# Seven block products for eight in the first MLP group as well, in another order, with one low part moved

## The chip, the cores and the metric

The kernel runs on one core of a Trainium2 chip. The metric is the device time of one execution in microseconds (us). The profile comes from one execution of its own; its times count from the first instruction.

## The reference, cut to what matters

One trunk layer runs on 128 context tokens and 1024 latent tokens (1152 columns, `D = 1024` channels): three mixers, a merge, a layer norm, then an MLP with 4096 hidden channels and a second layer norm. The change is in the MLP:

```python
hid = jnp.square(jax.nn.relu((x * (1 + scale2) + shift2) @ w_mlp_in))
x = layer_norm(ALPHA * x + gate2 * (hid @ w_mlp_out), lw["ln2_g"], lw["ln2_b"])
```

## The kernel before

**Number format and price.** Every float32 operand is split into a high and a low part in a reduced format, and each 128x128 by 128x384 block product is three matmuls: high x high, high x low, low x high. ScalarE makes high parts by a copy, VectorE makes low parts of tokens and GpSimd low parts of weights, both by a subtraction.

**Groups.** The 1152 tokens are three bands (b = 0, 1, 2) of 384. The 4096 hidden channels are 8 groups `i` of four tiles `j`. A group first has 12 "in" visits (tile j, band b: 24 matmuls each, line 2899), whose results ScalarE turns into relu (3082) and its square, the high part (3084), and VectorE into the low part (3390 or 3403). Then it has its output products, added into `x1` by VectorE (3440, or 3475 where the group is ordinary). Each visit takes the next of six PSUM banks, so a visit waits until the visit six places before it has been read out.

**Ordinary and fast groups.** Groups 0 and 7 make the output by ordinary products: 24 visits of 12 matmuls, 288 in all. Groups 1 to 6 (`FAST`) split it into four units `v` of two output tiles. In each, band 0 is made by ordinary products (steps 2 and 7, 12 matmuls each, line 2899), and bands 1 and 2, seen as a 2x2 block product, by seven block products in place of eight (steps 0, 1, 3, 4, 5, 6, 8, six matmuls each, line 2952): 66 matmuls to a unit, 264 to a group. The seven need sums of token blocks (`t_raw`, `t_hi`, `t_lo`, semaphores `t_made`, `t_high`, `t_split`) and sums of weight blocks (`s_raw`, `s_hi`, `s_lo`, semaphores `s_made`, `s_high`, `s_split`). The steps run in the order 0 to 8.

**Who makes the sums.** After the visits of band 2, VectorE makes token sums (`evac_fast`), ScalarE waits for them and copies the high parts (3089 for tiles 0 and 1, three copies on 3095 for tiles 2 and 3), and VectorE subtracts (3410, 3424). For each unit GpSimd makes the low part of the weights (2824), then in `sum_blocks` two halves of weight sums, each going to ScalarE (`sum_high`, 3103) and back to GpSimd (2817). For unit 0 the two `sum_high` stand in ScalarE's queue behind the "in" visits (j = 3, b = 0) and (j = 3, b = 1).

**Queues.** Every engine takes its instructions in program order. In `evac_in` ScalarE's order is: relu, square, the high parts of token sums with their wait, `sum_high` with its wait, then `unit_hi` (3056), the high part of the next weight unit, which releases GpSimd's line 2824. At step 0 of a unit ScalarE copies the product into `shared` (3197), a strip of SBUF; steps 3 and 6 add their bank to it in place, and its sums go to `x1`.

**Group 0.** While its "in" visits run, the first layer norm of band 2 is still being finished. ScalarE's queue then also holds 24 `residual` instructions (3140), eight behind each of three "in" visits. The visits of group 0 go by bands for tiles 0 to 2, then tile 3: (0,2), (1,2), (2,2), (3,0), (3,1), (3,2) are its last six (j, b).

Of the kernel before, what the change touches and what calls it, by code (L numbers as in the profile page):

```python
# [7 lines left out]
F32 = mybir.dt.float32  # L8
# [9 lines left out]
KD = D // P  # L18
# [2403 lines left out]
def merge_and_mlp(core, mod, merge):  # L2422
# [6 lines left out]
    with ExitStack() as ctx:  # L2429
# [48 lines left out]
        qs, sd = (yin_mem[:, (KD + 2 + n) * BW:(KD + 3 + n) * BW] for n in range(2))  # L2478
        rl = gt

        FAST = range(1, NHG - 1)
        t_hi, t_lo = ([t_mem[:, 2 * n * BW:2 * (n + 1) * BW] for n in range(c, c + 3)] for c in (0, 3))
        t_raw = [yin_mem[:, 2 * n * BW:2 * (n + 1) * BW] for n in range(3, 6)]
        s_hi = s_mem[:, 0:UW]
        s_lo, s_raw = ([x[:, c:c + UW // 2] for c in (T + BW, 2 * D + 2 * P)] for x in (s_mem, scr))
        y_raw = merge.y_raw[:, :, 1, :]
        shared = asq
        t_made, t_high, t_split, s_made, s_high, s_split, s_chain, copied = (
            sem(n) for n in ("t_made", "t_high", "t_split", "s_made", "s_high", "s_split", "s_chain", "copied"))

# [42 lines left out]
        for i in range(NHG):  # L2533
            u = M0 + UG * i
            pairs = [(j, b) for j in range(HG) for b in range(NB)]
            if i == 0:
                pairs = [(j, b) for b in range(NB) for j in range(3)] + [(3, b) for b in range(NB)]
            VISITS += [("in", i, j, b, u + j) for j, b in pairs]
            if i in FAST:
                VISITS += [("fast", i, step, v, u + HG + v) for v in range(KD // 2) for step in range(9)]  # L2540
                continue
            pairs = [(m, b) for m in range(KD) for b in range(NB)]
            if i == NHG - 1:
                pairs = [(m, b) for b in range(NB) for m in range(KD)]
            VISITS += [("out", i, m, b, u + HG + m // 2) for m, b in pairs]
# [27 lines left out]
            last_in[bank] = n  # L2573

        TAIL = len(VISITS) - NB * KD

        def fast_unit(i, v):

# [80 lines left out]
        with nc.Block() as block:  # L2659
# [120 lines left out]
            @block.gpsimd  # L2780
            def _(pool):
                pool.sem_inc(S.hi_done, 2)
                pool.memset(eps[:], LN_EPS).then_inc(const_done, 1)

                def split(u, par, q, used_at, width=UW):
                    S.split(pool, u, par, q, None, width, (used, used_at + USED0))

                for m in range(1, KD):
                    split(UNIT[LRU] + 2 * m, 0, m, 12 * m - 4)
                    split(UNIT[LRU] + 2 * m + 1, 1, m, 12 * m, 4 * P)  # L2790
                for ph in (GLU, GLA_, S5_):
                    with pool.Fori(0, 4) as i:
                        for j in range(2):

                            extra = 4 if ph == GLU and j == 0 else 0
                            split(UNIT[ph] + 2 * i + j, j, UNIT[ph] // 2 + i, USED[ph] + 16 * i + 8 * j - 8 + extra)
                sp = Chain(pool, s_chain)

                def sum_blocks(u, i, v):

                    q = fast_unit(i, v)
                    x11, x12, x21, x22 = (S.raw[u % 2][:, c * 2 * P:(c + 1) * 2 * P] for c in range(4))
                    for half in range(2):
                        one, two = s_raw[half][:, 0:2 * P], s_raw[half][:, 2 * P:]
                        if q:
                            a, c = divmod(q - 1, KD // 2)
                            pool.wait_ge(vis_mm, AT["fast", FAST[a], (3, 6)[half], c] + 1)
                        else:
                            pool.wait_ge(vis_mm, AT["in", FAST[0], 0, 0] + 1)
                        if half == 0:  # L2810
                            sp(pool.tensor_tensor(one, x21, x22, ALU.add))
                            pool.tensor_tensor(two, one, x11, ALU.subtract).then_inc(s_made, 1)
                        else:
                            sp(pool.tensor_tensor(s_raw[1], S.raw[u % 2][:, 0:UW // 2], S.raw[u % 2][:, UW // 2:], ALU.subtract))  # L2814
                            pool.tensor_tensor(two, one, two, ALU.add).then_inc(s_made, 1)
                        pool.wait_ge(s_high, 2 * q + half + 1)
                        pool.tensor_tensor(s_lo[half], s_raw[half], s_hi[:, half * UW // 2:(half + 1) * UW // 2].bitcast(F32),
                                           ALU.subtract).then_inc(s_split, 1)

                pool.wait_ge(row_used, 2 * NLATE)  # L2820
                pool.memset(ones, 1.0 / D).then_inc(const_done, 1)
                for u in range(U0, END):
                    pool.wait_ge(S.hi_done, u + 1)
                    pool.tensor_tensor(WLO[SLOT[u]], S.raw[u % 2], WHI[SLOT[u]].bitcast(F32),  # L2824
                                       ALU.subtract).then_inc(S.split_done, 1)
                    i, x = divmod(u - M0, UG)
                    if i in FAST and x >= HG:
                        sum_blocks(u, i, x - HG)
                for n in range(TAIL, len(VISITS)):
                    kind, i, m, b, u = VISITS[n]  # L2830
                    if m == KD - 1:
                        continue
                    xs, xk = xsum[:, band_cols(b)], x1[:, m, band_cols(b)]
                    pool.wait_ge(dve_free, FREED[n][1])
                    if m == 1:
                        ins = pool.tensor_tensor(xs, x1[:, 0, band_cols(b)], xk, ALU.add)
                    elif m:
                        pool.wait_ge(tail_sum, (KD - 2) * b + m - 1)
                        ins = pool.tensor_tensor(xs, xs, xk, ALU.add)
                    if m:  # L2840
                        ins.then_inc(tail_sum, 1)

            @block.tensor
            def _(pe):
# [59 lines left out]
                def fast(n):  # L2904
# [32 lines left out]
                    elif x == 4:  # L2937
                        pe.wait_ge(alo_done, EVAC[i, HG - 1, 2])
                        pe.wait_ge(s_split, q + 2)
                        w, r = block_sum(6), tokens(2, 2)  # L2940
                    elif x == 5:
                        w, r = block(2), tokens(2, 1)
                    elif x == 6:
                        pe.wait_ge(t_split, g + 7)
                        w, r = block_sum(4), tokens(0, 2)
                    else:
                        pe.wait_ge(t_split, g + 8)
                        w, r = block(6), sums(2)
# [58 lines left out]
            def _(act):  # L3007
# [163 lines left out]
                    if b and x >= 5:  # L3171
                        high(b - 1, (2 * x - 10, 2 * x - 9))
                first = NB * KD
                for n in range(first, AT["out", 0, 0, 0]):
                    evac_in(n)
                    if n == first:
                        high(1, (6, 7))
# [5 lines left out]
                    if first + 5 <= n < first + 5 + NB:  # L3183
                        for k in range(KD):
                            residual(n - first - 5, k)
                for n in range(AT["out", 0, 0, 0], len(VISITS)):
                    kind, i, x, b, u = VISITS[n]
                    if kind == "in":
                        evac_in(n)
# [1 line left out]
                    if kind == "fast" and x == 0:  # L3191
                        act.wait_ge(vis_mm, n + 1)
                        if b:
                            act.wait_ge(dve_free, FREED[AT["fast", i, 7, b - 1]][1])
                        else:
                            act.wait_ge(alo_done, EVAC[i, HG - 1, 2])
                        act.activation(shared, core.bank[BANK[n]][:, 0:BW], ACT.Copy).then_inc(copied, 1)
# [21 lines left out]
            def _(dve):  # L3219
# [174 lines left out]
                def evac_fast(i, j, b, r):  # L3394
# [2 lines left out]
                    hi, lo = yhi[:, KD + j, band_cols(b)].bitcast(F32), ylo[:, KD + j, band_cols(b)]  # L3397
                    t1, t2, t4 = (pair(t, kk) for t in t_raw)
                    t3 = y_raw[:, KD + kk, band_cols(2)]
                    if b == 1:  # L3400
                        own = t1 if j < 2 else t4
                        st(dve.tensor_tensor(own, r, r, ALU.mult))
# [9 lines left out]
                    else:  # L3412
# [6 lines left out]
                        dve.wait_ge(t_made, q + 2)  # L3419
                        highs = pair(t_hi[1], kk), yhi[:, KD + kk, band_cols(2)], pair(t_hi[2], kk)  # L3420
                        lows = pair(t_lo[1], kk), ylo[:, KD + kk, band_cols(2)], pair(t_lo[2], kk)
                        for x, t in enumerate((t2, t3, t4)):
                            dve.wait_ge(t_high, q + x)
                            dve.tensor_tensor(lows[x], t, highs[x].bitcast(F32), ALU.subtract).then_inc(t_split, 1)
                            if x == 0:
                                dve.tensor_tensor(lo, asq, hi, ALU.subtract).then_inc(alo_done, 1)
                        dve.wait_ge(t_split, q + 2)
                        dve.wait_ge(alo_done, EVAC[i, j, b])

                def evac_step(n):  # L3430

# [2 lines left out]
                    dve.wait_ge(vis_mm, n + 1)  # L3434
                    dve.wait_ge(dve_free, FREED[n + (x == 0)][1] - 1)
                    st.sync()

                    def add(src, r, b, c=1, c0=0, c1=BW):
                        m, cols = 2 * v + r, slice(b * BW + c0, b * BW + c1)
# [11 lines left out]
                        dve.wait_ge(dve_free, FREED[n][1])  # L3451
                        st.mark(add(shared, 0, 2))
                    elif x == 6:
                        dve.tensor_tensor(shared, shared, bank, ALU.add).then_inc(dve_free, 1)
                        dve.wait_ge(dve_free, FREED[n][1])
                        st.mark(add(shared, 1, 2))
                        st.mark(add(shared, 1, 1))
                    elif x in (2, 7):
                        r = x // 7
                        st.mark(add(bank, r, 0, 0, 0, TC))  # L3460
# [8 lines left out]
                def evac_out(n):  # L3469
                    kind, i, m, b, u = VISITS[n]  # L3470
                    dve.wait_ge(vis_mm, n + 1)
                    if n == AT["out", 0, 0, 0]:
                        dve.wait_ge(xa_done, NB * KD)
                    for c, c0, c1 in parts(b):
                        ins = dve.scalar_tensor_tensor(x1[:, m, c0:c1], core.bank[BANK[n]][:, c0 - b * BW:c1 - b * BW],
                                                       mod[:, 5 * KD + m, c:c + 1], x1[:, m, c0:c1], ALU.mult, ALU.add)
# [40 lines left out]
                for n in range(first + 4, len(VISITS)):  # L3517
# [3 lines left out]
                        continue  # L3521
                    if kind == "fast":
                        evac_step(n)
                        continue
                    evac_out(n)
                    if i == NHG - 1 and b:
# [170 lines left out]
```

## Time and profile before

| what | value |
|---|---|
| time, median of 3 runs (lowest to highest) | 2894.27 us (2890.03 to 2895.19) |
| the profiled execution: time, span from first to last instruction | 2894.54 us, 2892.7 us |
| busy in the span: TensorE, VectorE, ScalarE, GpSimd | 95%, 69%, 41%, 38% |
| granted TensorE clock, mean of the span | 0.984 of full |

Busy time alone doesn't say what an engine is worth: TensorE is busy for nearly the whole span, so the time is the work it has to do and the places where it stands.

### The profile page before, as it was taken

To read this page: it belongs to the slowest core of one execution; us is meant where nothing else is said; L and a number is where in the kernel's file an instruction comes from. 1 tells how busy PE (TensorE), PEld (TensorE's weight loads), DVE (VectorE), ACT (ScalarE), POOL (GpSimd) and SP (SyncE) were. 2 spreads that over 40 slices of the span, in tenths; PEclk is the share of its full clock that TensorE was granted. 3 is DMA by queue.
4 is the path that set the end of the run, shared out by engine and by line. 5 is a ranking of instruction groups with operands and counts; after the bars stand their busy time and mean duration, and the time that the engine had idled before them with its cause. 6 is when DMAs were issued, how large, how long until landed. Compare 5 with 4: busy or idle time off the path is not lost. (4 is left out here: it accounts for less than half of the span.)

```text
span 2892.7 us, 42067 instructions
## 1 busy us (share of the span) xinstructions
PE 2741.6 (95%) x16600; PEld 2692.4 (93%) x16600; DVE 1989.3 (69%) x2708; ACT 1199.5 (41%) x1837; POOL 1099.6 (38%) x772
## 2 busy tenths in 40 slices
PE   6999998899999998999999999999999999999996
PEld 6999997899999997999999999999899999999995
DVE  7678886455444899999953667777735577567646
ACT  2698996343544322444440311014633323322324
POOL 1344444111111265666623433333124355335523
PEclk9999999999999999999999999999999999999998
DMA  6121211101111454444473445333111111111111
GB/s 233 45 68 53 69 61 57 37 25 52 51 35 36 116 196 132 133 129 125 118 250 112 144 169 207 132 132 113 37 46 36 44 52 42 38 47 44 37 52 66
DMA packets 112932, 258.27 MB, mean 89 GB/s; under 512 B 22512, under 2 KB 56304, under 8 KB 112496
## 3 DMA queue, kind: packets, MB, share of 16 engines
q1 hardware_dynamic: 104544, 222.74, 24.2%
q10 hardware_dynamic: 8208, 33.10, 3.1%
q8 instruction: 117, 1.92, 0.3%
q14 instruction: 63, 0.52, 0.1%
HBM read 199.40 MB, written 56.37 MB: 88 GB/s over the span
## 5 line engine op out<-in xcount | busy, mean ns | idle before, releaser
L187 POOL TENSOR_TENSOR w_lo<-w_raw,w_hi 128x256 fp32r<-128x256 f32 x296 | 348.5, 1207 | 698.5 <-ACT w_hi L239 471.0
L2899 PE MATMUL bank<-mrg_y,w_hi 128*128 128x384 f32 x2352 | 601.8, 336 | 7.1 <-DVE x L3440 3.4
L2864 PE MATMUL bank<-mrg_y,w_hi 128*128 128x384 f32 x1728 | 441.8, 336 | 10.5 <-DVE x L3265 6.6
L2899 PEld LDWEIGHTS bank<-mrg_y,w_hi 128*128 128x128 f32 x2352 | 425.1, 188 | 13.5 <-DVE x L3440 4.6
L2899 PE MATMUL bank<-mrg_y,w_lo 128*128 128x384 f32 x1176 | 393.5, 335 | 0.0
L2824 POOL TENSOR_TENSOR w_lo<-w_raw,w_hi 128x1024 fp32r<-128x1024 f32 x69 | 169.9, 2463 | 469.4 <-ACT w_hi L3056 469.4
L2864 PEld LDWEIGHTS bank<-mrg_y,w_hi 128*128 128x128 f32 x1728 | 314.1, 189 | 11.8 <-POOL w_lo L231 8.4
L2864 PE MATMUL bank<-mrg_y,w_lo 128*128 128x384 f32 x864 | 290.0, 336 | 0.0
L1917 PE MATMUL bank<-hhi,w_hi 128*128 128x384 f32 x744 | 257.7, 346 | 6.6 <-ACT gate L2053 6.6
L1917 PE MATMUL bank<-hhi,w_lo 128*128 128x384 f32 x744 | 251.1, 338 | 0.0
L1917 PE MATMUL bank<-hlo,w_hi 128*128 128x384 f32 x744 | 250.9, 337 | 0.0
L477 PE MATMUL bank<-hhi,w_hi 128*128 128x384 f32 x648 | 219.5, 339 | 13.8 <-DVE hlo L817 10.1
L2899 PEld LDWEIGHTS bank<-mrg_y,w_lo 128*128 128x128 f32 x1176 | 221.3, 188 | 0.0
L477 PE MATMUL bank<-hlo,w_hi 128*128 128x384 f32 x648 | 219.0, 338 | 0.0
L477 PE MATMUL bank<-hhi,w_lo 128*128 128x384 f32 x648 | 218.9, 338 | 0.0
L228 POOL TENSOR_TENSOR w_hi<-w_raw,zero 128x1024 fp32r<-128x1024 f32 (+1 forms) x38 | 72.0, 1896 | 274.0 <-PE bank L2864 264.5
L2864 PEld LDWEIGHTS bank<-mrg_y,w_lo 128*128 128x128 f32 x864 | 163.4, 189 | 0.0
L1917 PEld LDWEIGHTS bank<-hhi,w_hi 128*128 128x128 f32 x744 | 141.7, 190 | 13.6 <-issue 13.0
L1917 PEld LDWEIGHTS bank<-hlo,w_hi 128*128 128x128 f32 x744 | 141.6, 190 | 0.0
L1917 PEld LDWEIGHTS bank<-hhi,w_lo 128*128 128x128 f32 x744 | 141.2, 190 | 0.0
L477 PEld LDWEIGHTS bank<-hhi,w_hi 128*128 128x128 f32 x648 | 123.5, 191 | 14.2 <-DVE hlo L817 10.2
L2648 ACT ACTIVATE mrg_y<-yin 128x1152 fp32r<-128x1152 f32 x28 | 41.0, 1482 | 209.7 <-PE bank L2864 194.5
(495 smaller groups left out, 6607.7 us busy)
## 6 DMA issues: line engine op xcount, KB each, us to landing
w_raw<-in_mlp_units SPq DMA_DIRECT2D x64, 512.0 KB, 3.6
w_raw<-in_s_units SPq DMA_DIRECT2D x32, 512.0 KB, 4.5
mrg_scr<-in_w_ada_rows SPq DMA_DIRECT2D x32, 512.0 KB, 3.7
mid_gates<-gate ACTq DMA_DIRECT2D x24, 576.0 KB, 3.7
gt<-mid_gates SPq DMA_DIRECT2D x24, 576.0 KB, 3.9
w_raw<-in_gla_units SPq DMA_DIRECT2D x25, 512.0 KB, 3.7
w_raw<-in_lru_units SPq DMA_DIRECT2D x24, 512.0 KB, 3.7
x<-in_x_t SPq DMA_DIRECT2D x16, 576.0 KB, 9.9
```

What stands on the lines that cost most here:

```text
L187: ins = pool.tensor_tensor(lo[:, part], raw[:, part], hi[:, part].bitcast(F32), ALU.subtract)
L228: pool.tensor_tensor(self.hi[par][:, w], self.raw[par][:, w], self.core.zero.to_broadcast([P, width]), ALU.add).then_inc(self.hi_done, 1)
L477: mm = pe.matmul(out, wts[u % 2][:, w], r[:, k, cols], start=(k == 0 and n == 0), stop=(k == KD - 1 and n == 2))
L1917: mm = pe.matmul(out, wts[par][:, w], r[:, k, cols], start=(k == 0 and x == 0), stop=(k == KD - 1 and x == 2))
L2648: act.activation(dst, src, ACT.Copy).then_inc(hi_f, 1)
L2824: pool.tensor_tensor(WLO[SLOT[u]], S.raw[u % 2], WHI[SLOT[u]].bitcast(F32), ALU.subtract).then_inc(S.split_done, 1)
L2864: mm = pe.matmul(out, wt[par][:, w], r[:, slot, cols], start=(k == 0 and n == 0), stop=(k == len(order) - 1 and n == 2))
L2899: mm = pe.matmul(out, wt[SLOT[u]][:, w], r[:, k, band_cols(b)], start=(k == first and y == 0), stop=(k == last and y == 2))
```

## The change

Group 0 becomes fast (`FAST = range(NHG - 1)`). The steps of a unit run in another order: 0, 1, 2, 7, 5, 3, 4, 6, 8 in the first unit of a group, 0, 2, 5, 1, 3, 4, 6, 7, 8 in the others. The low part of one token sum (step 8's, tile 3) is no longer made with the others but after the sums of step 1 (`last_low`). Step 6 writes its sum to a PSUM bank (`closing`) and no longer back to `shared`, so that the next unit's copy waits for step 6 and not for step 7. GpSimd's low part of unit 1's weights waits for seven of the eight token sums' low parts. For group 0 a token square that would lie on memory still in use by the layer norm goes to `closing`.

```diff
-        FAST = range(1, NHG - 1)
+        FAST = range(NHG - 1)
+        FIRST_STEPS, STEPS = (0, 1, 2, 7, 5, 3, 4, 6, 8), (0, 2, 5, 1, 3, 4, 6, 7, 8)
...
-        shared = asq
+        shared, closing = asq, core.bank[6][:, 0:BW]
...
-                VISITS += [("fast", i, step, v, u + HG + v) for v in range(KD // 2) for step in range(9)]
+                VISITS += [("fast", i, step, v, u + HG + v) for v in range(KD // 2) for step in (STEPS if v else FIRST_STEPS)]
...
-                            pool.wait_ge(vis_mm, AT["in", FAST[0], 0, 0] + 1)
+                            pool.wait_ge(vis_mm, AT["in", FAST[0], HG - 1, 0] + 1)
...
                 for u in range(U0, END):
+                    i, x = divmod(u - M0, UG)
                     pool.wait_ge(S.hi_done, u + 1)
+                    if i in FAST and x == HG + 1:
+                        pool.wait_ge(t_split, 8 * (i - FAST[0]) + 7)
                     pool.tensor_tensor(WLO[SLOT[u]], S.raw[u % 2], WHI[SLOT[u]].bitcast(F32),
...
                     elif x == 5:
+                        pe.wait_ge(alo_done, EVAC[i, HG - 1, 1])
                         w, r = block(2), tokens(2, 1)
...
                         if b:
-                            act.wait_ge(dve_free, FREED[AT["fast", i, 7, b - 1]][1])
+                            act.wait_ge(dve_free, FREED[AT["fast", i, 6, b - 1]][1])
...
+                    if i == 0 and j == 0:
+                        t1 = closing
+                    elif i == 0:
+                        dve.wait_ge(lo_done, NB * KD)
...
-                        for x, t in enumerate((t2, t3, t4)):
+                        for x, t in enumerate((t2, t3, t4)[:5 - j]):
...
-                        dve.wait_ge(t_split, q + 2)
+                        dve.wait_ge(t_split, q + 4 - j)
                         dve.wait_ge(alo_done, EVAC[i, j, b])
+
+                def last_low(i):
+
+                    g = 8 * (i - FAST[0])
+                    dve.wait_ge(t_high, g + 8)
+                    dve.tensor_tensor(pair(t_lo[2], 1), pair(t_raw[2], 1), pair(t_hi[2], 1).bitcast(F32),
+                                      ALU.subtract).then_inc(t_split, 1)
+                    dve.wait_ge(t_split, g + 8)
...
                     elif x == 6:
-                        dve.tensor_tensor(shared, shared, bank, ALU.add).then_inc(dve_free, 1)
+                        dve.tensor_tensor(closing, shared, bank, ALU.add).then_inc(dve_free, 1)
                         dve.wait_ge(dve_free, FREED[n][1])
-                        st.mark(add(shared, 1, 2))
-                        st.mark(add(shared, 1, 1))
+                        st.mark(add(closing, 1, 2))
+                        st.mark(add(closing, 1, 1))
...
                     if kind == "fast":
                         evac_step(n)
+                        if b == 0 and x == 1:
+                            last_low(i)
                         continue
```

The rest of the diff moves the wait for `xa_done` to group 0's first step and replaces the loop bound `AT["out", 0, 0, 0]` by `OUT0`.

## Rows read from the trace of the kernel before

**Rows 1.** Chain that ended last: start, us, what; the lines with their number of instructions.

```profile
2363.34 37.45 PE bank L2899 x216
...
2717.59 5.99 PE bank L2952 x24
```

**Rows 2.** TensorE's waits from 1940 us on: total us, times, longest us.

```profile
PE bank L2952 <- DVE t_mem L3424: 13.5, 6, 2.2
...
PE bank L2899 <- DVE x L3440: 3.4, 4, 0.9
```

**Rows 3.** Timeline of TensorE: start, us, instruction; in brackets the idle time before and its releaser.

```profile
2101.59 0.61 PE L2899 MATMUL bank<-mrg_y,w_hi 128*128 128x384 f32 x2 [1.31 <-POOL w_lo L2824]
...
2214.07 0.51 PE L2952 MATMUL bank<-mrg_y,w_hi 128*128 128x384 f32 x2
...
2313.80 0.51 PE L2952 MATMUL bank<-mrg_y,w_hi 128*128 128x384 f32 x2
...
2320.36 1.28 PE L2952 MATMUL bank<-t_mem,s_mem 128*128 128x384 f32 x6 [2.24 <-DVE t_mem L3424]
...
2325.64 0.61 PE L2899 MATMUL bank<-mrg_y,w_hi 128*128 128x384 f32 x2 [0.87 <-DVE x L3440]
...
2328.86 0.33 PE L2952 MATMUL bank<-mrg_y,w_hi 128*128 128x384 f32 x1
```

**Rows 4.** Timeline of VectorE in group 2, at its first unit.

```profile
2320.61 0.55 DVE L3424 TENSOR_TENSOR mrg_y<-mrg_y_raw,mrg_y 128x384 fp32r<-128x384 f32 x1
2321.07 0.55 DVE L3424 TENSOR_TENSOR t_mem<-yin,t_mem 128x384 fp32r<-128x384 f32 x1
2321.66 2.64 DVE L3440 SCALAR_TENSOR_TENSOR x<-mrg_scr,mod,x 128x384 f32<-128x384 f32 x1
2324.44 1.98 DVE L3440 SCALAR_TENSOR_TENSOR x<-bank,mod,x 128x384 f32<-128x384 f32 x4
...
2333.11 2.24 DVE L3440 SCALAR_TENSOR_TENSOR x<-mrg_scr,mod,x 128x384 f32<-128x384 f32 x1
```

**Rows 5.** Timeline of ScalarE in group 2: visit (2,2), `sum_high` twice, unit 1's `unit_hi`, the copy.

```profile
2301.51 0.49 ACT L3082 ACTIVATE gt<-bank 128x384 f32<-128x384 f32 x1 [3.11 <-PE bank L2899]
...
2305.23 1.04 ACT L3056 ACTIVATE w_hi<-w_raw 128x1024 fp32r<-128x1024 f32 x1
...
2311.07 0.63 ACT L3103 ACTIVATE s_mem<-mrg_scr 128x512 fp32r<-128x512 f32 x1 [3.87 <-POOL mrg_scr L2812]
...
2315.68 0.63 ACT L3103 ACTIVATE s_mem<-mrg_scr 128x512 fp32r<-128x512 f32 x1 [3.03 <-POOL mrg_scr L2815]
...
2320.09 1.05 ACT L3056 ACTIVATE w_hi<-w_raw 128x1024 fp32r<-128x1024 f32 x1
2321.04 0.47 ACT L3197 ACTIVATE mrg_scr<-bank 128x384 f32<-128x384 f32 x1
```

**Rows 6.** Timeline of GpSimd in group 2: the low parts of units 0, 1 and 2.

```profile
2306.35 2.67 POOL L2824 TENSOR_TENSOR w_lo<-w_raw,w_hi 128x1024 fp32r<-128x1024 f32 x1 [10.91 <-ACT w_hi L3056]
...
2321.22 2.67 POOL L2824 TENSOR_TENSOR w_lo<-w_raw,w_hi 128x1024 fp32r<-128x1024 f32 x1 [3.53 <-ACT w_hi L3056]
...
2332.55 2.39 POOL L2824 TENSOR_TENSOR w_lo<-w_raw,w_hi 128x1024 fp32r<-128x1024 f32 x1
```

**Rows 7.** Timeline of ScalarE in group 0: visit (1,2), its `unit_hi`, visit (2,2).

```profile
2103.79 0.47 ACT L3082 ACTIVATE gt<-bank 128x384 f32<-128x384 f32 x1
...
2104.73 1.05 ACT L3056 ACTIVATE w_hi<-w_raw 128x1024 fp32r<-128x1024 f32 x1
...
2110.49 0.48 ACT L3082 ACTIVATE gt<-bank 128x384 f32<-128x384 f32 x1
```

**Rows 8.** Timeline of ScalarE in group 3: visit (1,2) and the `unit_hi` behind it.

```profile
2388.34 0.49 ACT L3082 ACTIVATE gt<-bank 128x384 f32<-128x384 f32 x1 [3.11 <-PE bank L2899]
...
2391.23 1.05 ACT L3056 ACTIVATE w_hi<-w_raw 128x1024 fp32r<-128x1024 f32 x1
```

**Rows 9.** Windows: stretch, length, busy us (instructions) of PE, PEld, DVE, ACT, POOL; granted clock, DMA.

```profile
2720.00:2724.00 4.00, 4.00 (x18) 4.00 (x18) 3.69 (x6) 0.63 (x1) 3.18 (x4) 0.69 0.00 0
```

More of the change, by code:

```diff
@@ L2575, in merge_and_mlp @@
         TAIL = len(VISITS) - NB * KD
+        OUT0 = NB * KD + HG * NB
         def fast_unit(i, v):
@@ L2822, in _ @@
                 for u in range(U0, END):
+                    i, x = divmod(u - M0, UG)
                     pool.wait_ge(S.hi_done, u + 1)
+                    if i in FAST and x == HG + 1:
+                        pool.wait_ge(t_split, 8 * (i - FAST[0]) + 7)
                     pool.tensor_tensor(WLO[SLOT[u]], S.raw[u % 2], WHI[SLOT[u]].bitcast(F32),
                                        ALU.subtract).then_inc(S.split_done, 1)
-                    i, x = divmod(u - M0, UG)
                     if i in FAST and x >= HG:
@@ L3173, in _ @@
                 first = NB * KD
-                for n in range(first, AT["out", 0, 0, 0]):
+                for n in range(first, OUT0):
                     evac_in(n)
@@ L3185, in _ @@
                             residual(n - first - 5, k)
-                for n in range(AT["out", 0, 0, 0], len(VISITS)):
+                for n in range(OUT0, len(VISITS)):
                     kind, i, x, b, u = VISITS[n]
@@ L3436, in evac_step @@
                     st.sync()
+                    if n == OUT0:
+                        dve.wait_ge(xa_done, NB * KD)
                     def add(src, r, b, c=1, c0=0, c1=BW):
@@ L3471, in evac_out @@
                     dve.wait_ge(vis_mm, n + 1)
-                    if n == AT["out", 0, 0, 0]:
-                        dve.wait_ge(xa_done, NB * KD)
                     for c, c0, c1 in parts(b):
```

## The prediction

> **What bounds the kernel now.** I read the page first: TensorE is busy for 95% of the span, so what counts is its number of matmuls and the places where it stands. The chain of waits gives the price of a matmul: 216 in a row take 37.45 us, 0.1734 us each [rows 1]. A unit of 66 is then 11.44 us, a fast group's output (264) 45.77 us, an ordinary one's (288) 49.93 us. Next I read TensorE's waits over the MLP. Two kinds come back in the fast groups: the token sum of step 3, 13.5 us in six waits, and a bank that VectorE hasn't yet read out, 3.4 us in four [rows 2]. The timeline shows both in the first unit of group 2: step 0 starts at 2313.80, step 3 only at 2320.36 after 2.24 us idle, step 7 at 2325.64 after 0.87 us idle, and unit 1 at 2328.86 [rows 3]. That is 15.06 us for 11.44 us of work, 3.6 us lost; later units stand nowhere.
>
> Then I read the other engines around these places. Step 7 waits for step 1's bank. VectorE frees it late because the add before it, of step 0's product, takes 2.64 us, where the four behind it take 1.98 us together [rows 4]. That add reads two strips of SBUF, and GpSimd's low part of unit 1's weights, also from SBUF, runs from 2321.22 to 2323.89 [rows 6]; the add ends 0.4 us behind it. Two units later it is the same: the add of 2333.11 takes 2.24 us [rows 4], under a low part that starts at 2332.55 [rows 6].
>
> **The new order in groups 1 to 6.** I place the new steps on group 2's times. Steps 0, 1, 2, 7, 5 run without a pause from 2313.80 and end at 2321.08; step 3's sum has been there since 2320.36 [rows 3], so its wait of 2.24 us is gone. Step 4 ends at 2323.16. The eighth visit of the unit, now step 6, needs the sixth before it, step 1's bank, as step 7 did. What is late next is therefore this bank: the stall moves two steps on.
>
> When is it free? The first add needs ScalarE's copy, which starts at 2321.04 behind `unit_hi` and takes 0.47 us [rows 5]; the change touches neither. The low part of unit 1 now waits for the seventh token low part, which ends at 2320.61 + 0.55 = 2321.16 [rows 4], before the 2321.22 at which it starts today [rows 6]. So GpSimd is still first and the add still waits. What falls away is the eighth token low part at 2321.07 [rows 4], which overlaps the start of the weights' low part: that takes 2.67 us there and 2.39 us without such a neighbour [rows 6], so the bank may come 0.28 us earlier. Step 6 starts between 2325.36 and 2325.64. Then step 8 needs step 2's bank. After step 1's adds VectorE has `last_low`, 0.55 us [rows 4], some 0.1 us for waiting on its own result (my estimate from the small pauses between 2321.07 + 0.55, 2321.66 and 2324.44), and the two adds of step 2: of the four in 1.98 us the first two are done 1.2 us in, when TensorE starts at 2325.64 [rows 3, 4], so these two take 0.8 us. Step 8 thus starts 1.45 us after step 6 instead of 1.04, and unit 1 starts 2.49 us after step 6. Today it starts 3.22 us after step 7 [rows 3]. The gain is 0.73 us, or 1.01 us with the 0.28; I take 0.9 because the overlap is seen in the row. Six groups: -5.4 us (-4.4 to -6.1).
>
> In later units step 7 waits for step 2's bank of its own unit. On group 2's times that is 2333.11 + 2.24 + 0.8 = 2336.15 [rows 4] against a start at 2327.96 + 48 x 0.1734 = 2336.28: just hidden. If it is not, a group pays some tenths; bound 0 to 0.3, I take 0. Step 6's sums from PSUM, the copy released by step 6 and the explicit wait of step 5 cost nothing: they lie on VectorE and ScalarE behind a TensorE that is still at work, and step 5's tokens are made before step 3's.
>
> **Group 0.** It saves 24 matmuls, 4.16 us. But its weight sums come late, because ScalarE's queue is full. Where token sums follow a visit, ScalarE stands for VectorE and copies: from visit (1,2)'s relu to the next `unit_hi` it takes 2391.23 - 2388.34 = 2.89 us [rows 8], in group 0 today 2104.73 - 2103.79 = 0.94 us [rows 7]. So visits (0,2) and (1,2) each push the queue by 1.95 us, and `residual` and all that follows is already back to back there. The relu of (2,2) moves from 2110.49 [rows 7] to 2114.39. Its three copies make 2305.23 - 2301.51 = 3.72 us [rows 5], so (3,0) is read at 2118.11, and the first `sum_high` behind it runs at 2119.05. What it needs is there: unit 0's `unit_hi` goes from 2104.73 to 2108.63, the low part starts 1.13 us after it (2321.22 - 2320.09) and the first sum is made 2311.07 - 2306.35 = 4.72 us later [rows 5, 6], at 2114.48. The second `sum_high` follows 2315.68 - 2311.07 = 4.61 us after the first [rows 5], at 2123.66. From there the way to unit 1 is that of group 2: 2328.86 - 2315.68 = 13.18 us [rows 3, 5], less the 0.9. Unit 1 starts at 2135.94, and three units end at 2170.27. Today group 0 ends at 2214.07 - 49.93 = 2164.14, 288 matmuls before group 1's step 0 [rows 3]. Group 0 becomes 6.1 us longer, not 4.16 shorter. On the way TensorE's tile 3, which already waits for GpSimd at 2101.59 [rows 3], waits 1.95 us more, and step 1 stands some 4 us for its weight sum; both lie inside the 6.1, since ScalarE's chain ends later than they do.
>
> **The clock.** In group 6 the 24 matmuls from step 3 to step 6 take 5.99 us in place of 4.16 [rows 1], at a granted clock of 0.69 in 2720 to 2724 [rows 9], that is partly at 1.2 GHz, after the same pause of 2.24 us. Two of six groups show no bank wait (four waits in [rows 2]): there the slow matmuls filled it, and it cost about 0.6 us each (5.99 against 5.28 from 2320.36 to 2325.64, less the drain of the last matmul). In the new order the pause (2.2 us) stands in front of steps 6 and 8; little waiting is left behind it to hide slow matmuls. Each such event costs 1.7 less the 0.4 us wait of step 8, 1.3 us. If two of seven groups have one, that is +2.6 - 1.2 = +1.4 us.
>
> **Sum.** 2894.54 (the profiled execution, 0.27 above the median) - 5.4 + 6.1 + 1.4 = 2896.6; against the median 2896.4. I say 2896.5: no change that can be told, since about 0.2% (5.8 us) is what a measurement of this kernel tells from none.
>
> **Rivals.**
> A, faster: VectorE's first add starts ahead of GpSimd's low part. Today it is 0.44 us behind (2321.66 and 2321.22 [rows 4, 6]); the copy would have to end before 2321.16. Step 6 then starts at about 2323.4, but `last_low`, from two SBUF strips, now stands behind the low part until 2324.6, and step 8 starts near 2326.0: 0.9 us more in each of seven groups, no slow clock: 2894.5 + 6.1 - 0.9 - 6 x 1.8 - 1.2 = 2887.7. Against it: nothing in the diff moves the copy. The Trainium skill (SBUF — State Buffer, "Who interferes with whom") says that a VectorE instruction with two SBUF inputs and a GpSimd instruction that reads SBUF exclude each other, and that the first to issue keeps the ports to its end. By that rule the order at the start decides everything here, and a copy half a microsecond earlier would give 2887.7 in place of 2896.5; the trace agrees with the blocking.
>
> B, group 0's sums are in time after all: then group 0 behaves like the others, 4.16 saved against 11.44 + 2.7 for its first unit, about 1.5 us shorter instead of 6.1 longer: 2889.0. It needs ScalarE not to stand at (0,2), (1,2), (2,2), which the rows speak against.
>
> C, slower: the pause before step 6 lowers the clock in every fast group. From five of seven on it decides: -5.4 + 6.1 - 1.2 + 5 x 1.3 = +6.0; with seven 2894.5 + 8.6 = 2903.1. For it: the pause is the same 2.2 us, with 0.4 us more right behind. Against it: today two of six. The Trainium skill (TensorE: Matmul & The Clock Gate, "What's actually happening") says that the slow clock is the default and that only activity releases it, so that pauses are paid for again afterwards; by that rule any gap between matmuls is a candidate and C's 2903.1 is what it would give at worst, while the trace shows it in a third of the groups.
>
> That the change doesn't do what it says, seven products for eight without a gain, is the forecast itself for group 0.
>
> **Chances.** The forecast 0.62 (2893.4 with no slow clock and 1.01 per group, to 2900.3 with four slow groups and 0.73); A 0.10; B 0.10; C 0.18. Faster by over 0.2%: A, and a little of B and of the forecast, 0.13. Slower: most of C and the forecast's upper edge, 0.19. Within: 0.68. The range leaves out A and the upper half of C: 2889 to 2902.5.
>
> **What would show it.** Right: no wait of step 3 in groups 1 to 6, a wait of some 2 us before step 6 released by VectorE's 3440, one of 0.4 us before step 8; first adds still 2.2 to 2.6 us; unit 0 of group 0 some 19 to 22 us long, with a pause behind step 0 that ends at `s_mem`; group distances near 98.4 us where the clock holds. Wrong: first adds of 0.6 us, no pause in group 0, or a granted clock well under 1 in the first units of most groups.

## The result

| | time before | time after | ratio, 95% interval |
|---|---|---|---|
| median (lowest to highest), 20 runs each | 2892.86 us (2889.24 to 2895.35) | 2897.32 us (2892.09 to 2899.90) | 1.0014 (1.0008 to 1.0021) |

The change made the kernel 4.5 us slower, within 0.2%. The profiled execution after took 2897.65 us (span 2895.9), 3.1 us more than the one before. But in the first layer norm the changed kernel's execution is the earlier one by 3.0 us: its third variance, a fixed point of the program, starts at 2076.58 before and at 2073.54 after. Two executions of one and the same kernel (runs 5 and 10 below) are 2.4 us apart there, so I put this down to chance and compare the stretch from there to the start of group 7's "in" visits. The two lines are from TensorE's timeline and from the chain that ended last, of the kernel before:

```profile
2076.58 0.91 PE L2974 MATMUL bank<-yin,mrg_scr 128*128 128x384 f32 x2 [1.11 <-DVE yin L3355]
...
2761.02 49.94 PE bank L2899 x288
```

and of the kernel after, with the starts of groups 1 to 6 between them:

```profile
2073.54 0.91 PE L2979 MATMUL bank<-yin,mrg_scr 128*128 128x384 f32 x2 [1.10 <-DVE yin L3360]
...
2168.97 37.45 PE bank L2903 x216
...
2268.64 37.45 PE bank L2903 x216
...
2368.27 37.45 PE bank L2903 x216
...
2466.62 37.45 PE bank L2903 x216
...
2566.27 37.45 PE bank L2903 x216
...
2664.59 37.45 PE bank L2903 x216
...
2764.25 49.93 PE bank L2903 x288
```

The stretch grew from 684.44 to 690.71 us, by 6.3. Group 0's part (to the start of group 1) went from 87.7 us to 95.4: +7.7. (Before, group 1 starts 288 matmuls, 49.93 us, ahead of the 2214.07 of [rows 3], at 2164.14; the chain dates each start 0.16 us later than the timeline.) Groups 1 to 6 went from 596.7 to 595.3: -1.4. Their distances after are of two kinds, 98.35 us twice and 99.65 four times. Before they were 99.3 (four of six) and 99.75 (twice).

TensorE's waits over the same stretch, after, answer to [rows 2]; the token sum of step 3 is gone from the list:

```profile
PE bank L2957 <- DVE x L3459: 14.7, 7, 2.1
PE bank L2903 <- POOL w_lo L2829: 3.7, 2, 3.2
PE bank L2957 <- POOL s_mem L2819: 2.5, 1, 2.5
```

In their place stand seven waits of 2.1 us for a bank that VectorE holds, one in each fast group. TensorE's timeline shows group 0's pauses, then step 6 in group 2 (slow matmuls behind it) and in group 3 (full clock); it answers to [rows 3]:

```profile
2100.41 0.62 PE L2903 MATMUL bank<-mrg_y,w_hi 128*128 128x384 f32 x2 [3.18 <-POOL w_lo L2829]
...
2118.29 2.09 PE L2957 MATMUL bank<-t_mem,s_mem 128*128 128x384 f32 x6 [2.51 <-POOL s_mem L2819]
...
2130.49 1.32 PE L2957 MATMUL bank<-mrg_y,s_mem 128*128 128x384 f32 x6 [2.07 <-DVE x L3459]
...
2330.03 2.24 PE L2957 MATMUL bank<-mrg_y,s_mem 128*128 128x384 f32 x6 [2.11 <-DVE x L3459]
2332.07 0.84 PE L2957 MATMUL bank<-t_mem,w_hi 128*128 128x384 f32 x2
...
2429.66 1.34 PE L2957 MATMUL bank<-mrg_y,s_mem 128*128 128x384 f32 x6 [2.11 <-DVE x L3459]
...
2432.14 0.51 PE L2957 MATMUL bank<-mrg_y,w_hi 128*128 128x384 f32 x2
```

Why the bank is late is seen on VectorE and GpSimd in group 2 (as [rows 4] and [rows 6]): the add from `shared` begins 0.34 us behind the start of GpSimd's low part and ends 0.4 us behind its end. So do the first adds of all 28 fast units: wherever in a low part they begin, they end 0.41 to 0.42 us behind its end.

```profile
2326.25 2.45 DVE L3459 SCALAR_TENSOR_TENSOR x<-mrg_scr,mod,x 128x384 f32<-128x384 f32 x1 [0.49 <-ACT mrg_scr L3202]
2328.83 1.14 DVE L3459 SCALAR_TENSOR_TENSOR x<-bank,mod,x 128x384 f32<-128x384 f32 x2
```

```profile
2325.91 2.38 POOL L2829 TENSOR_TENSOR w_lo<-w_raw,w_hi 128x1024 fp32r<-128x1024 f32 x1 [3.62 <-DVE mrg_y L3433]
```

Windows of 4 us that begin 1.6 to 2.4 us ahead of step 6, in groups 1 to 5 (the column before the last two is the granted clock), show where the clock fell: in groups 1, 2 and 4.

```profile
2228.00:2232.00 4.00, 1.89 (x9) 1.53 (x8) 3.74 (x8) 0.63 (x1) 3.18 (x4) 0.89 0.00 0
2328.00:2332.00 4.00, 1.97 (x6) 1.97 (x7) 3.74 (x8) 0.63 (x1) 3.18 (x4) 0.76 0.00 0
2428.00:2432.00 4.00, 2.34 (x12) 2.05 (x13) 3.65 (x9) 0.63 (x1) 3.18 (x4) 1.00 0.01 2
2526.00:2530.00 4.00, 1.98 (x6) 1.98 (x7) 3.74 (x8) 0.63 (x1) 3.18 (x4) 0.76 0.00 0
2626.00:2630.00 4.00, 2.35 (x12) 2.04 (x13) 3.65 (x9) 0.63 (x1) 3.18 (x4) 1.00 0.00 0
```

What a fall of the clock costs is seen on the chain, in the 18 matmuls from step 6 to step 0 of unit 1, in group 0 and in group 3:

```profile
2130.49 5.20 PE bank L2957 x18
...
2429.66 3.68 PE bank L2957 x18
```

ScalarE in group 0, from the relu of (2,2) to the second `sum_high` (as [rows 7]):

```profile
2111.22 0.47 ACT L3087 ACTIVATE gt<-bank 128x384 f32<-128x384 f32 x1
...
2115.83 0.61 ACT L3108 ACTIVATE s_mem<-mrg_scr 128x512 fp32r<-128x512 f32 x1
...
2120.73 0.63 ACT L3108 ACTIVATE s_mem<-mrg_scr 128x512 fp32r<-128x512 f32 x1 [3.36 <-POOL mrg_scr L2817]
```

With the 3.04 us added by which this execution is ahead, these are 2114.26, 2118.87 and 2123.77; forecast were 2114.39, 2119.05 and 2123.66.

### The profile page after: what moved, and what is told of

The parts are those of the page before. It is cut to its first block and busy times, and to the rows that moved or that the text cites. A ratio compares the mean times of both kernels' runs of the same rounds, so it can differ in the third digit from the quotient of the medians.

```text
span 2895.9 us, 42226 instructions
## 1 busy us (share of the span) xinstructions
PE 2742.1 (95%) x16576; PEld 2692.4 (93%) x16576; DVE 2016.9 (70%) x2750; ACT 1207.0 (42%) x1857; POOL 1115.2 (39%) x796
## 5 line engine op out<-in xcount | busy, mean ns | idle before, releaser
L2903 PE MATMUL bank<-mrg_y,w_hi 128*128 128x384 f32 x2224 | 570.7, 337 | 5.4 <-POOL w_lo L2829 4.0
L2868 PE MATMUL bank<-mrg_y,w_hi 128*128 128x384 f32 x1728 | 440.5, 335 | 10.2 <-DVE x L3270 6.9
L2903 PEld LDWEIGHTS bank<-mrg_y,w_hi 128*128 128x128 f32 x2224 | 404.0, 189 | 10.3 <-POOL w_lo L2829 4.9
L2903 PE MATMUL bank<-mrg_y,w_lo 128*128 128x384 f32 x1112 | 373.1, 335 | 0.0
L2868 PEld LDWEIGHTS bank<-mrg_y,w_hi 128*128 128x128 f32 x1728 | 312.6, 188 | 11.9 <-POOL w_lo L231 10.1
L2868 PE MATMUL bank<-mrg_y,w_lo 128*128 128x384 f32 x864 | 289.2, 335 | 0.0
L2903 PEld LDWEIGHTS bank<-mrg_y,w_lo 128*128 128x128 f32 x1112 | 209.9, 189 | 0.0
L3459 DVE SCALAR_TENSOR_TENSOR x<-bank,mod,x 128x384 f32<-128x384 f32 (+2 forms) x308 | 157.5, 542 | 19.8 <-DVE x L3459 0.5
L2868 PEld LDWEIGHTS bank<-mrg_y,w_lo 128*128 128x128 f32 x864 | 162.7, 188 | 0.0
L477 PEld LDWEIGHTS bank<-hhi,w_hi 128*128 128x128 f32 x648 | 123.5, 191 | 14.2 <-DVE hlo L817 10.2
```

Of the source, the lines that this page charges most:

```text
L477: mm = pe.matmul(out, wts[u % 2][:, w], r[:, k, cols], start=(k == 0 and n == 0), stop=(k == KD - 1 and n == 2))
L2868: mm = pe.matmul(out, wt[par][:, w], r[:, slot, cols], start=(k == 0 and n == 0), stop=(k == len(order) - 1 and n == 2))
L2903: mm = pe.matmul(out, wt[SLOT[u]][:, w], r[:, k, band_cols(b)], start=(k == first and y == 0), stop=(k == last and y == 2))
L3459: return dve.scalar_tensor_tensor(x1[:, m, cols], src[:, c0:c1], mod[:, 5 * KD + m, c:c + 1], x1[:, m, cols], ALU.mult, ALU.add)
```

## The experiments

Edits are to the changed kernel unless said otherwise. "Stretch" is the one defined above, from the one profile of each kernel; the early part of the program, which varies by some us from execution to execution, is not in it. Each ratio is to runs of the kernel before made together with that kernel's (medians 2891.93 to 2893.22).

| kernel | time, us | ratio to before, 95% interval | stretch, us (to before) |
|---|---|---|---|
| before | 2892.86 | | 684.4 |
| the change | 2897.32 | 1.0014 (1.0008 to 1.0021) | 690.7 (+6.3) |
| 1 group 0 ordinary | 2888.86 | 0.9987 (0.9978 to 0.9996) | 680.3 (-4.2) |
| 2 old order | 2899.61 | 1.0023 (1.0014 to 1.0032) | 690.7 (+6.3) |
| 3 first add from PSUM | 2878.89 | 0.9955 (0.9942 to 0.9969) | 671.3 (-13.2) |
| 4 no residual (work left out) | 2885.93 | 0.9976 (0.9967 to 0.9985) | 676.2 (-8.2) |
| 5 = 1 + 3 | 2875.79 | 0.9938 (0.9924 to 0.9951) | 666.9 (-17.6) |
| 6 = 3, residual on VectorE | 2879.81 | 0.9957 (0.9943 to 0.9970) | 670.4 (-14.0) |
| 7 no wait on GpSimd | 2894.49, one run | | 687.2 (+2.8) |
| 8 low parts together | 2895.80, one run | | 687.6 (+3.1) |
| 9 = 3, residual late | 2873.58 | 0.9941 (0.9927 to 0.9954) | 666.7 (-17.7) |
| 10 = 5 again | 2877.40 | 0.9947 (0.9933 to 0.9960) | 666.9 (-17.6) |
| 11 = 9, residual in a gap | 2872.96 | 0.9929 (0.9916 to 0.9943) | 664.6 (-19.8) |
| 12 = 5 with the old order | 2888.36 | 0.9985 (0.9976 to 0.9994) | 682.8 (-1.7) |

**1. Group 0 as before, the rest of the change kept.**

```diff
-        FAST = range(NHG - 1)
+        FAST = range(1, NHG - 1)
```

> Group 0 keeps its ordinary output; order, last_low, closing and the wait on GpSimd stay in groups 1 to 6. My theory (group 0 pays 6 to 8 us for its late weight sums; a fast group gains 1.0 us where the clock holds and loses 0.3 us where it falls behind the pause): 1 to 5 us faster than before, 5 to 8 us faster than the changed kernel. Rival (group 0 is harmless, the new order is what costs): as slow as the changed kernel, 4 us above before.

The time fell below before by 0.13%, and by 8.5 us (median) below the change, a little more than expected. The stretch is 10.4 us shorter: group 0's 7.7, and the rest because two of groups 1 to 6 ran slow in this profile and four in that of the change. My theory holds: seven products for eight in group 0 is the part that costs.

**2. The old order, group 0 fast.**

```diff
-        FIRST_STEPS, STEPS = (0, 1, 2, 7, 5, 3, 4, 6, 8), (0, 2, 5, 1, 3, 4, 6, 7, 8)
+        FIRST_STEPS = STEPS = tuple(range(9))
```

> The changed kernel with steps 0 to 8 in their old order in every unit, group 0 fast. My theory (the order saves 1.0 us a group where the clock holds): the 2.2 us wait of step 3 and the wait of step 7 for its bank are back, group 0 as late as in the changed kernel; 6 to 9 us above before, 2 to 5 above the changed kernel. Rival (the order is worth nothing, because the slow clock eats it): equal to the changed kernel within 1.5 us.

TensorE's waits over the stretch; the first and the last of these lines are the old ones back, seven and five times:

```profile
PE bank L2957 <- DVE t_mem L3433: 15.7, 7, 2.2
PE bank L2957 <- POOL s_mem L2819: 4.1, 1, 4.1
...
PE bank L2903 <- DVE x L3459: 3.3, 5, 0.7
```

The median is 2.3 us above the change, at the lower edge of what I expected, and the stretch of the one profile is equal. The waits are as my theory has them; the time does not part it from the rival, because in this profile one group of six ran slow behind its pause and in that of the change four. By itself the new order is worth little while the first add blocks.

**3. The first add from PSUM.** The copy waits for that add, and `last_low` comes after step 2's adds.

```diff
-                        dve.wait_ge(copied, fast_unit(i, v) + 1)
-                        st.mark(add(shared, 0, 1))
+                        add(bank, 0, 1).then_inc(added, 1)
+                        dve.wait_ge(added, fast_unit(i, v) + 1)
...
+                        act.wait_ge(added, fast_unit(i, b) + 1)
                         act.activation(shared, core.bank[BANK[n]][:, 0:BW], ACT.Copy).then_inc(copied, 1)
```

> The changed kernel, but VectorE's first add of a unit reads step 0's product from its PSUM bank, ScalarE's copy to shared waits for that add, and last_low comes after step 2's adds. My theory (the pause before step 6 is the first add, with two SBUF operands, standing behind GpSimd's low part): the add takes 0.6 us, the pause of 2.1 us goes, some 0.3 us may stand before steps 4 and 8, and with the pause the slow clock goes; 1.9 us in each of seven groups and 1.3 us in about five: 16 to 22 us faster than the changed kernel, 12 to 18 below before. Rival (VectorE's later adds or the wait put on GpSimd hold the bank): the pause stays within 0.5 us and the time is that of the changed kernel.

18.4 us faster than the change. The wait for the bank is gone and waits of 0.2 us for the copy are left:

```profile
PE bank L2903 <- POOL w_lo L2829: 3.6, 2, 3.2
PE bank L2957 <- POOL s_mem L2819: 2.5, 1, 2.5
...
PE bank L2957 <- ACT mrg_scr L3203: 1.2, 6, 0.2
```

The pause before step 6 was this add behind GpSimd's low part. The add now also begins earlier, because it no longer waits for the copy, but that is not what shortens it: in the change itself 20 adds of this size from PSUM begin while such a low part runs, and take 0.61 to 0.62 us each, against 0.97 to 2.70 (median 2.46) for the 28 from `shared`. **5.** With group 0 ordinary as well:

> Group 0 ordinary and the first add read from PSUM, both edits above in one. My theory: the two gains add up, 15 to 21 us below before and 2 to 7 us faster than with group 0 fast. Rival (once the pause is gone, fast group 0 pays for itself): slower than the run with group 0 fast and the add from PSUM.

Both gains are there, 17 us below before (against 3, 4.4 us of stretch; the intervals of the times overlap). Its VectorE and GpSimd in group 2 show five adds from PSUM in 2.63 us while the low part runs, and then `last_low`, from SBUF, behind the low part's end and in 1.06 us, where the token low parts before it took 0.55:

```profile
2320.91 2.63 DVE L3460 SCALAR_TENSOR_TENSOR x<-bank,mod,x 128x384 f32<-128x384 f32 x5
2323.45 1.06 DVE L3444 TENSOR_TENSOR t_mem<-yin,t_mem 128x384 fp32r<-128x384 f32 x1
```

```profile
2321.02 2.39 POOL L2829 TENSOR_TENSOR w_lo<-w_raw,w_hi 128x1024 fp32r<-128x1024 f32 x1 [3.62 <-DVE mrg_y L3434]
```

The Trainium skill (SBUF — State Buffer, "Who interferes with whom") says that a VectorE instruction with at most one SBUF input, outside the two-port modes, doesn't contend with GpSimd. The adds from PSUM agree: 0.5 us each beside the low part, against 2.45 us for the one from `shared`.

**12. The add from PSUM with the old order** (`STEPS` as in 2, group 0 ordinary).

> Group 0 ordinary, steps 0 to 8 in the old order, the first add read from PSUM. My theory (the old order waits for the token sums of step 3 whatever the bank does): step 3 waits 2.2 us in each of six groups, step 7 no longer for its bank; 0.9 us a group is all that the add brings here, 2 to 7 us below before, 11 us or more slower than with the new order. Rival (the first add was the whole cost and the order brings nothing): as fast as group 0 ordinary with the new order, 16 us below before.

Step 3 waits as before, with no bank behind it:

```profile
PE bank L2957 <- DVE t_mem L3434: 13.5, 6, 2.2
```

So of the 17.6 us of stretch that 5 gains, the order alone brings 4.2 (run 1), the add alone 1.7 (this run), and the two together the other 11.7. Either one leaves a pause of 2 us; only with both is there none. Much of the 11.7 is the clock behind these pauses. Where it held, a group takes 99.30 us in before, 98.35 in run 1, 98.16 in this run and 96.54 in run 5: what only the two together bring is 0.67 us of work a group, 4 us in six. The rest are groups that ran slow: two in the profile of run 1, four in this one, none in run 5.

**4. No residual.** Left out: the 24 `residual` instructions (line 3140 of the kernel before).

```diff
-                    act.activation(xk, xk, ACT.Identity, scale=ga[:, k:k + 1], bias=ba[:, k:k + 1]).then_inc(xa_done, 1)
+                    act.sem_inc(xa_done, 1)
```

> The changed kernel without the 24 residual instructions (x1 is then left without the scale and shift of the first layer norm; only their counts are raised). My theory (ScalarE's full queue makes group 0's weight sums late): the pause behind step 0 of group 0 goes, its unit 0 takes about 14.5 us as in the others, 6 to 9 us faster than the changed kernel, 2 to 5 below before. Rival (the weight sums are late because GpSimd or the token sums of group 0 are): less than 2 us faster.

11 us faster than the change, 2 more than expected (two slow groups fewer in its profile are 2.6 us of the 14.5 in the stretch). In group 0 the pause behind step 0 is gone and step 6's is 1.18 us:

```profile
2123.47 1.31 PE L2957 MATMUL bank<-mrg_y,s_mem 128*128 128x384 f32 x6 [1.18 <-DVE x L3459]
```

ScalarE's queue is what makes the weight sums of group 0 late.

**6. Sixteen of them on VectorE instead** (`dve.tensor_scalar`, 2, 4, 8 and 2 behind the visits (0,2), (1,2), (2,2), (3,0)), with the first add from PSUM.

> The first add read from PSUM, group 0 fast, and the 16 residual instructions of bands 1 and 2 on VectorE, between its evacuations of group 0's last in visits, in place of ScalarE. My theory: ScalarE reads visit (3,0) of group 0 some 9 us earlier, the pause at step 1 goes, group 0 gains its 4.16 us: 5 to 8 us faster than the run with only the add from PSUM, 1 to 5 us faster than the one with group 0 ordinary, 19 to 23 below before. Rival (group 0 can't be made to pay; VectorE, now full, is late with the token sums): not faster than group 0 ordinary.

The rival was right: no faster than 3, slower than 5. ScalarE is early now, but waits for VectorE's token sums, and TensorE waits 4.19 us at step 2 for the low part of (3,0), which VectorE makes behind eight residuals:

```profile
2121.24 0.98 PE L2903 MATMUL bank<-mrg_y,w_hi 128*128 128x384 f32 x2 [4.19 <-DVE mrg_y L3397]
```

```profile
2099.41 2.95 DVE L3511 TENSOR_SCALAR x<-x,mrg_scr 128x384 f32<-128x384 f32 x2
...
2113.39 6.64 DVE L3511 TENSOR_SCALAR x<-x,mrg_scr 128x384 f32<-128x384 f32 x8
...
2121.13 0.87 DVE L3511 TENSOR_SCALAR x<-x,mrg_scr 128x384 f32<-128x384 f32 x2
```

**9. Residuals later, on ScalarE.** A unit's adds touch only its own two output tiles, so units 2 and 3 need theirs later; first add from PSUM.

```diff
-                        for k in range(KD):
+                        for k in range(KD // 2):
                             residual(n - first - 5, k)
...
+                    if i == 0 and x == 8 and b < 2:
+                        for k in (2 * b + 4, 2 * b + 5):
+                            for band in range(NB):
+                                residual(band, k)
```

> The first add read from PSUM, group 0 fast, all residual instructions on ScalarE again, but in the in visits of group 0 only those of the four output tiles of units 0 and 1; those of units 2 and 3 stand behind ScalarE's last work for units 0 and 1, and VectorE's first add of a unit waits for what its unit needs. My theory (ScalarE's queue in front of the weight sums is what makes group 0 late): the queue is 7 us shorter, visit (3,0) is read some 7 us earlier, the pause before step 1 goes, the pause before tile 3 shrinks below 1.5 us, unit 0 of group 0 is as long as in the other groups; 4 to 7 us faster than the run with only the add from PSUM, 1 to 4 us faster than group 0 ordinary. Rival (group 0 is late anyway, as with the residual on VectorE): not faster than group 0 ordinary.

5.3 us faster than 3 (medians); against 5 the intervals overlap, and the stretches are equal. The pause at step 1 is gone, and one is left that I had not foreseen, for the copy behind the six residuals in unit 1:

```profile
2135.47 1.33 PE L2957 MATMUL bank<-mrg_y,s_mem 128*128 128x384 f32 x6 [1.93 <-ACT mrg_scr L3203]
```

**11. The same residuals behind the first `sum_high` of step 3** (`x == 3` for `x == 8`), where ScalarE waited 3.8 us for GpSimd.

> As the run with the late residual, but the residual instructions of units 2 and 3 stand directly behind the first sum_high of step 3 in units 0 and 1, where ScalarE waited 3.6 to 3.8 us for GpSimd, and no longer in front of the copy of the next unit. My theory: the wait of 1.9 us for that copy in group 0 goes, nothing else moves; the stretch from the third variance to group 7's in visits gets 1.5 to 2 us shorter, 19 to 23 us below before. Rival: the second sum_high and with it GpSimd come late and the stretch stays as it is.

That wait is gone and the stretch is 2.1 us shorter, as expected. This is the lowest median here, 0.71% below before; the times of 9 and 11 overlap, and only the stretch tells them apart. **10.** Group 0 ordinary with the add from PSUM once more, beside run 9:

> Group 0 ordinary and the add from PSUM once more, on the same chip as the run with the late residual: 16 to 19 us below before.

14.5 us by medians, 15.3 by the ratio, a little less than expected, with the same stretch as 5. Against 5 and 10 fast group 0 in run 11 gains 2.3 us of the stretch, of the 4.16 us of matmuls saved.

**7 and 8. The wait on GpSimd taken out; the eighth low part made with the others** (one run each).

> The changed kernel without the wait of GpSimd's low part of unit 1 for the token low parts. My theory: the wait costs and gives nothing; the low part starts within 0.1 us of where it does, the first add takes 2.4 to 2.6 us, the pause before step 6 stays at 2.0 to 2.1 us. Rival (the wait holds GpSimd up and so the bank): the pause shrinks by 0.3 us or more in each group.

> The changed kernel with the eighth token low part made with the others again, no last_low. My theory: GpSimd's low part takes 2.6 to 2.7 us again, the pause before step 6 grows by 0.2 to 0.3 us, the wait before step 8 of some 0.4 us goes; a group is at most 0.3 us shorter or longer, in time nothing that one look shows. Rival (last_low is what costs): 0.6 us and more a group.

Seven waits of 14.2 us in all (2.03 each) without the wait, 15.7 (2.24) with the low parts together. Groups that kept the clock are 98.25 us apart in both, 98.35 in the change. So the wait and the late low part, as parts of the change, are worth at most 0.1 us a group, and cost rather than give.

## Why the prediction was right, and where it was off

The forecast, no change that can be told, came out, at 2897.3 for 2896.5. Step by step:

- **The new order.** Right: the wait of step 3 is gone, a wait for step 1's bank stands before step 6, and unit 1 starts 2.48 us after step 6 in group 3 (2.49 forecast; the 0.4 us before step 8 is not seen as a wait of its own). A group that keeps the clock is 0.96 us shorter (0.9 forecast). Run 3 shows the cause of the wait.
- **Group 0.** The mechanism was right and, up to the second `sum_high`, within 0.2 us; run 4 shows it. The size, 6.1 us, was too small: it is 7.7. Of the other 1.6 us, 1.5 is the slow clock behind step 6: the 18 matmuls from step 6 to step 0 of unit 1 take 5.20 us by the chain, 3.68 in group 3. In runs 7 and 8, where the clock held at this place, group 0 is 6.1 us longer than before, as forecast. Step 1 stood 2.5 us and not some 4: behind the pause of tile 3 the clock fell (0.57 of full from 2101 to 2105), and slow matmuls filled the difference. Where it held there (1.00, runs 2 and 8), step 1 stood 4.1 us.
- **The clock.** The price was right, 1.3 us (99.65 against 98.35), while the two slow groups of before cost 0.45 each (99.75 against 99.30), not 0.6. The count was the term that was mis-sized: two of seven forecast, five of seven in this profile (groups 0, 1, 2, 4 and 6). Over groups 1 to 6 of the five profiled kernels with the new order and the add from `shared` (the change, 1, 4, 7, 8) it is 14 of 30. So the -4.0 us that I forecast for the order and the clock together was -1.4 over groups 1 to 6, and the fifth slow group is the 1.5 in group 0.
- **Sum.** +7.7 - 1.4 = +6.3 us of stretch, forecast +2.1. The medians differ by 4.5: the runs of the change go from 2892.09 us at a granted clock of 0.985 to 2899.90 at 0.981, so the count of slow groups in the one profile need not be that of the median run. That 2896.5 came so near has luck in it: the median of before over 20 runs is 1.4 us lower than over the three shown.
- **Rivals.** A did not occur, for the reason given: the add began 0.34 us behind the low part. Run 3 frees the bank by another way and gains more than A's sum: its add takes 0.6 us also beside a low part, and `last_low` stands behind step 2's adds. What each of the two brings was not tested apart. B is refuted by the pause of 2.51 us. C occurred at its lower edge and is where the forecast's error lies: its sum for five slow groups of seven, +6.0, is close to the stretch's +6.3.

What stays open is why a pause of 2.1 us lowers the clock in one group and not in the next. The Trainium skill (TensorE: Matmul & The Clock Gate, "What's actually happening") says that activity releases the slow clock; the traces agree so far as in runs 5 and 11, where no wait of TensorE is longer than 0.2 us from group 1 on, the granted clock stays at 1.00 in every 8 us from 2160 us to the start of group 7. That two equal pauses end at different clocks, no run here explains.

## What to carry to other kernels

When a wait on the engine that sets the time is closed by a new order, walk on to the next wait with the same clock in hand: here two pauses of 2 us lay behind one another, either repair alone brought 2 or 4 us, and both together 17.6, in part because with the last pause the slow clock went too. A cheaper form of the work must also be fed: group 0 saved 4.16 us of matmuls and lost some 12, 1.5 of them to the slow clock and the rest to an auxiliary queue that was already full, and the work in front of the sums could be moved later but not to a neighbour. Read a small operand from PSUM where GpSimd works on SBUF at the same time.

## What the runs showed of the hardware

VectorE's multiply-add with two scalars per partition (128x384, one tensor operand, in SBUF) took 0.44 us with GpSimd quiet (0.87 for two), 0.83 on average in a run of eight beside GpSimd's sums (6.64), and 2.95 for two, the first just ahead of a GpSimd low part and the second with it (0.48 and 2.56). The two-operand add from SBUF is not the only form that GpSimd holds up.
